# Issuing the first group's bias strips behind the next group's early weight loads

**Profile.** One profiled execution on the slowest core, in us unless ns is written; L12 is line 12 of the kernel. 1 busy time (PEld: TensorE's weight loads), 2 busy tenths in 40 slices (PEclk: granted clock), 3 DMA queues, 4 the chain that ended last, 5 costly groups with the idle time before them and its releaser, 6 DMA issues. The chain is left out here.

```text
span 1647.6 us, 22937 instructions
## 1 busy us (share of the span) xinstructions
PE 1432.7 (87%) x7770; PEld 1109.4 (67%) x7770; DVE 814.8 (49%) x2008; ACT 520.9 (32%) x954; POOL 110.4 (7%) x150
## 2 busy tenths in 40 slices
PE   6989989999998789899989989997774888888496
PEld 3868777887777677688658657766453666666285
DVE  2138667756776201433763683582643445554312
ACT  4233244244423111112333332333541433333102
POOL 0011121112211000010000000000000000000000
PEclk7989999999999899899989999997796999998798
DMA  6076355555544280133143123203107555443211
GB/s 174 4 205 201 110 185 180 174 162 182 182 146 143 77 232 24 58 97 91 39 91 91 39 62 93 64 0 99 44 1 158 157 149 147 138 129 130 64 51 52
DMA packets 145093, 182.23 MB, mean 111 GB/s; under 512 B 46996, under 2 KB 108876, under 8 KB 144668
## 3 DMA queue, kind: packets, MB, share of 16 engines
q1 hardware_dynamic: 133416, 140.53, 29.4%
q0 software_dynamic: 11584, 40.57, 8.8%
HBM read 158.93 MB, written 26.52 MB: 113 GB/s over the span
## 5 line engine op out<-in xcount | busy, mean ns | idle before, releaser
L275 PE MATMUL psum<-arena 128*128 128x260 f32 x1536 | 352.7, 387 | 8.1 <-DMA arena<-in_ssd_w_in 8.1
L275 PEld LDWEIGHTS psum<-arena 128*128 128x128 f32 x1536 | 290.5, 191 | 56.9 <-DMA arena<-in_ssd_w_in 8.5
L328 PE MATMUL psum<-arena 128*128 128x128 f32 (+9 forms) x1372 | 205.5, 294 | 118.3 <-DVE arena L1948 32.1
L328 PEld LDWEIGHTS psum<-arena 128*128 128x128 f32 (+9 forms) x1372 | 158.0, 150 | 177.0 <-issue 75.4
L1581 PE MATMUL psum<-arena 128*128 128x260 f32 x1120 | 264.9, 391 | 3.5 <-PEq L191 2.5
L1581 PEld LDWEIGHTS psum<-arena 128*128 128x128 f32 x1120 | 210.4, 192 | 49.7 <-issue 12.4
L1077 PE MATMUL psum<-arena 128*128 128x260 f32 x656 | 151.7, 396 | 6.7 <-PEq L600 4.8
L1077 PEld LDWEIGHTS psum<-arena 128*128 128x128 f32 x656 | 129.5, 198 | 28.6 <-issue 7.5
L1821 ACT ACTIVATE arena<-arena 128x128 f32<-128x128 f32 (+3 forms) x128 | 71.9, 562 | 163.6 <-DVE arena L1965 158.6
L1217 PE MATMUL psum<-arena 128*128 128x252 f32 x512 | 118.0, 390 | 5.4 <-ACT arena L1212 5.4
L1872 DVE TENSOR_TENSOR arena<-psum,arena 128x260 f32<-128x260 f32 x100 | 42.8, 428 | 149.4 <-PE psum L1581 140.1
(11 more groups left out here) (274 smaller groups left out, 1630.5 us busy)
## 6 DMA issues: line engine op xcount, KB each, us to landing
arena<-in_cache_kv SPq DMA_DIRECT2D x125, 256.0 KB, 4.5
arena<-in_ssd_w_in SPq DMA_DIRECT2D x16, 1024.0 KB, 5.4
arena<-in_nsa_w_in SPq DMA_DIRECT2D x16, 1024.0 KB, 5.1
arena<-scr_rows POOLq DMA_DIRECT2D x16, 520.0 KB, 6.6
arena<-in_ssd_w_in SPq DMA_DIRECT2D x16, 512.0 KB, 5.4
arena<-scr_rows POOLq DMA_DIRECT2D x8, 1024.0 KB
arena<-in_state_ssm POOLq DMA_DIRECT2D x16, 512.0 KB, 5.7
arena<-scr_bc SPq DMA_DIRECT2D x16, 512.0 KB, 4.1
```

The costliest lines, as they stand in the source:

```text
L275: mm = nc.tensor.matmul(psum[:, b + h, 0:HALF], w[:, k, n % 2 * P:(n % 2 + 1) * P], xn[:, k, h * HALF:(h + 1) * HALF], start=(k == 0), sto ...
L328: return nc.tensor.transpose(out, in_, ident[0:k, 0:k])
```

**Timings so far.**

| what | value |
|---|---|
| time, median of 3 runs | 1643.23 us (1641.43 to 1649.18) |
| the profiled execution's own time | 1649.18 us |
| its span | 1647.6 us |
| TensorE matmuls busy (PE) | 1432.7 us, 87% |
| VectorE busy (DVE) | 814.8 us, 49% |
| ScalarE busy (ACT) | 520.9 us, 32% |
| GpSimd busy (POOL) | 110.4 us, 7% |
| DMA queue q1, which SyncE's issues go to | 140.53 MB, 29.4% |
| granted TensorE clock over the span | 0.93 of full |

**Task.**

```python
def block_step(args):                       # one block of 64 queries
    qg = qb.astype(f32) * scale
    s_c = einsum('bqgrd,bcgd->bgrqc', qg, kc) + tab[:, :, rel_bucket(dist_c)]      # compressed
    p_c = masked_softmax(s_c, dist_c >= 0)
    o_c = einsum('bgrqc,bcgd->bqgrd', p_c, vc)
    ...
    s_s = einsum('bqgrd,bgqksd->bgrqks', qg, k_sel) + tab[g6, r6, rel_bucket(dist_s)]            # selected
    ...
    s_w = einsum('bqgrd,bkgd->bgrqk', qg, kvw[:, :, 0]) + tab[:, :, rel_bucket(dist_w)]  # window
    ...
```

**Modification.**

`strips(0)` is no longer issued at the start of the block. It is issued in turn 0, behind the early loads of group 1 and ahead of the stores, as the later turns do it. The later turns stay as they were.

```diff
@@ def turn(i, more=True, first=False), SyncE
                     early_loads(i + 1)
                 if not first:
                     sp.wait_ge(s_out.sem, s_out.at(i, 0))
-                    strips(i)
+                strips(i)
                 stores(i)
                 if more:
                     late_loads(i + 1)
 
-            strips(0)
             late_loads(0, True)
             turn(0, first=True)
             with sp.Fori(1, G - 1) as i:
```

**Effect.** Run time went up by 0.72%.

| what | before | after |
|---|---|---|
| time, median of 18 runs each | 1646.16 us (1637.84 to 1660.25) | 1657.3 us (1650.56 to 1667.6) |
| ratio after to before | | 1.0072, 95% interval 1.0049 to 1.0094 |
| span of the profiled execution | 1647.6 us | 1660.7 us |
| TensorE busy / granted clock | 1432.7 us / 0.93 | 1438.5 us / 0.93 |

What follows compares the result with a forecast made beforehand. TensorE was taken to set the pace in the third block. The sum on the path was 0 us, with perhaps 1 or 2 us of wait, giving 1643.7 us, practically the time before, range 1640 to 1649 us.

Steps and rivals of the forecast that it cites:

- The start of the block: Where the eight strip issues leave, in the third block: nothing waits for SyncE there, so no gain was expected.
- SyncE's place in time: Group 0's strips, behind group 1's early loads: issues start at 743.3 us and end by 748.2, 4.9 us for eight.
- the delayed stores: Behind group 0's strips: the eleven stores move back by about 4 us, with 0 us on the path.
- the load of z weights behind them: Beginning at 751.84 us, moves back about 4 us; needed for pair 4 of group 1, some 100 us later.
- the landing: Group 0's strips landed by about 750.5 us, 1.6 us before TensorE's transposes of bct at 752.11.
- same order, other slack: Group 1's order taken for group 0: strips issued 860.75 to 865.65 us, transfers over about 2.1 us after 865.
- The stated way to the other side: At group 0's transposes: loads land 4 us late, half clock adds 5 us, giving 1652 us; slower by over 0.5%: 0.06.

**Why the prediction was wrong.**

The prediction said no change, 1643.7 us with a range of 1640 to 1649, and gave slower by over 0.5% a chance of 0.06. Measured was 1657.3 us beside 1646.16, a ratio of 1.0072 (1.0049 to 1.0094). The mechanism was wrong, and not only the number.

**The main cause.** The eight strip DMAs of group 0, moved behind the early loads, were first issued at 742.77 us, and TensorE was ready for them 8.8 us later, at about 751.6. The four of them that load `bct` have 31 rows each and run one behind the other on one DMA engine, at 25 GB/s for 254,000 bytes, 10.2 us. That engine's sixteenth of the four DMAs of 128 rows (1.05 MB) is by estimate another 2.6 us. In the trace the first 2 KB packet of the strips began at 744.56 us and the last ended at 758.08, 13.5 us later, and TensorE went on at 758.69. It stood still for 7.10 us, and its clock fell to 1.2 GHz, which cost about 2.4 us more in the transposes and matmuls behind; a wait of 0.32 us that the kernel before had there was gone: 9.15 us in all. With 32 rows in each of these DMAs, in the same late place, there was no wait and the ratio to the kernel before was 1.0006 (0.9981 to 1.0031). With only the 31-row DMAs late the wait was 4.30 us and the ratio 1.0023 (1.0006 to 1.0041); with only the 128-row DMAs late, which are four fifths of the bytes, there was no wait and the ratio was 0.9988 (0.9962 to 1.0015). With the stores held back until after the transposes the wait stayed, at 7.29 us, and the ratio was 1.0056 (1.0033 to 1.0079).

**What held.** The start of the block gained nothing from the eight issues that left it: from its first projection matmuls to the hidden-layer matmuls of group 0 it took 67.19 us before and 67.20 after. SyncE's place in time was right: the strips were expected to be issued from 743.3 to 748.2 us and were from 742.77 to 747.07. Nothing waited for the delayed stores or for the load of z weights behind them, as was expected. That load moved from 751.84 to 761.97 us, by 10 us and not by the expected 4: the second store's issue alone took 4.59 us, against 0.64 before. The timeline of SyncE after the change:

```profile
742.77 1.14 SPq L1447 DMA_DIRECT2D arena<-scr_f  x1
...
746.77 0.30 SPq L1449 DMA_DIRECT2D arena<-scr_f  x1
747.12 1.23 SPq L1455 DMA_DIRECT2D out_kv_prompt<-arena  x1
748.40 4.59 SPq L1457 DMA_DIRECT2D out_win_prompt<-arena  x1
...
761.97 15.80 SPq L1251 DMA_DIRECT2D arena<-in_nsa_w_in  x2
```

**The step that failed: the landing.** The prediction took the end of the transfers from group 1, which has the same order of issues: a mean DMA share of 0.42 in the 5 us after 865 was read as 2.1 us of full work, then silence. So it put the landing of group 0's strips at about 750.5 us, 2.3 us behind the last issue; by its own rows it is 1.5 us (867.1 against 865.65), so 749.7, a slip that changed nothing. The share was in truth 0.76 and 0.86 in the two microseconds after 865, 0.30 in the next, and then a thin line, one engine of sixteen (stretch of the kernel before, with bounds, length, the busy times, clock, DMA share and GB/s):

```profile
868.00:873.00 5.00, 4.94 (x43) 4.01 (x43) 0.80 (x2) 2.55 (x4) 0.00 (x0) 1.00 0.07 27
```

The last 2 KB packet of group 1's strips ended at 875.92 us, 8.8 us behind the 867.1 that was read. A completion is not at the end of the average; it is at the end of the slowest engine. The price could be read off the kernel before without any change: its strips, issued on idle queues at 675.0 us, kept an engine busy until 689.7, with a share of 0.08 over the last 8.7 us. The first issue at 742.77 plus those 14.7 us gives 757.5 us, and TensorE went on at 758.69. The page "DMA: Bandwidth & Descriptors" of the Trainium skill has the rule behind it, in the section "Why a DMA increments its semaphore by 16 and not by 1": the engines used are the largest number up to 16 that divides the slowest dimension. The run with 32 rows agrees with it: the strips' packets took 5.7 us there instead of 13.5.

**The analogy that failed: same order, other slack.** The prediction took group 1's timing over to group 0. Group 1 issues its strips behind early loads too, and nothing waits. But in its turn the early loads begin at 847.95 us and its transposes come at 881.91, 34.0 us later, since the last attention steps of group 0 lie between (kernel before):

```profile
847.95 0.40 SPq L1238 DMA_DIRECT2D arena<-in_nsa_w_in  x1
...
881.91 1.19 PE L328 MATMUL psum<-arena 31*128 31x31 f32 x16
```

Group 0 has no attention steps before it: from the early loads at 733.51 to its transposes at 752.11 are 18.6 us. The same 15 us of transfer fit in the one gap behind the early loads' issues (21.2 us, from the first strip issue at 860.75) and not in the other (8.8 us).

**The stated way to the other side** was this mechanism in kind, a late landing, a pause, a lower clock, with 4 us of wait and 1652 us. The wait was 7.10 us. The clock's part was put at 5 us, as if 5 us of work at full clock took twice as long; the half clock lasted some 5 us behind the pause, from 758.69 to between 763 and 764, and that cost about 2.4. Its chance was far too small because the landing had been taken as known.

**What stays open.** The 9.15 us are 0.56% of 1646 and lie inside the measured interval; the middle of it is 11.9 us. In the profiled pair the changed kernel is 8.56 us behind at the matmuls that write the compressed branch's output (786.56 against 778.00 us) and 13.1 us at the end, so about 4.5 us come later. Some of it lies in matmuls at half clock. Here are 16 matmuls of group 1's turn in the kernel before, then after the change:

```profile
919.15 3.78 PE L1591 MATMUL psum<-arena 128*128 128x260 f32 x16
927.53 5.46 PE L1590 MATMUL psum<-arena 128*128 128x260 f32 x16
```

The granted clock in that stretch was 1.00 before and 0.66 after the change:

```profile
927.00:932.00 5.00, 5.00 (x17) 3.54 (x14) 3.21 (x14) 2.46 (x9) 2.06 (x4) 0.66 0.88 264
```

The kernel with 32 rows, which did not wait for its strips, has the same drop: its 16 matmuls begin at 927.71 us and take 5.46 us too, at 0.66. So a drop there does not need the pause. With only the 128-row DMAs late the 16 matmuls took 3.78 us again. Whether the shift in time makes such drops more frequent, or whether they fell this way by chance, was not settled: the profiled span of the kernel with 32 rows, 1665.6 us with a clock of 0.918, shows that executions differ by this much anyway.

**What to carry to other kernels.**

Before a load is moved later, measure how long it takes from first issue to last byte where it stands now, and hold that against the gap at its new place, not against the same order elsewhere in the program. Look at the DMA share in narrow stretches: a level of 0.06 to 0.07 of sixteen engines was one engine working alone here, and a mean over a wider stretch hides it. Look at the number of rows of each DMA too: the DMAs of 31 rows, a prime number, ran at 25 GB/s, where the loads and strips ahead of them together moved 222; one unused row more (31 to 32) took the wait away.

**What the runs showed of the hardware.**

- Four DMAs of 31 rows of 2 KB ran at 25 to 26 GB/s together, with a share of 0.06 to 0.07 of sixteen engines. Their packets of 2 KB followed one behind the other, 84 ns each; issued apart from the 128-row DMAs, their 124 packets took 10.2 us. With 32 rows in each, TensorE waited for none of them.
- While the late 31-row DMAs were under way, DMAs behind them took longer to issue: the second store took 4.59 us, and 4.62 us with only the 31-row DMAs late. It took 0.63 to 0.64 us with 32 rows, with only the 128-row DMAs late, and with the stores held back. After the change the load of z weights behind the stores started 10.1 us later than before.
- In pauses of TensorE of 7.10 and 4.30 us its clock fell to 1.2 GHz. In the first case it was still there at 763 us, 4.3 us after work went on.
